# Attention with values and ones in one full-width product, and a rearranged fill order

### What is the reference?

```python
def attn_shortconv_mixer(h, w_in, q_g, k_g, conv_w, w_out, tables):
    proj = h @ w_in
    q, k, v, gate_b, gate_c, conv_in = jnp.split(proj, splits, axis=-1)
    q = apply_axial_rope(rmsnorm(q.reshape(B, S, N_Q_HEADS, HEAD_DIM), q_g), tables)
    k = apply_axial_rope(rmsnorm(k.reshape(B, S, N_KV_HEADS, HEAD_DIM), k_g), tables)
    attn_out = gqa_block_attention(q, k, v)       # softmax(q k / 8) v, no mask
    conv_out = gate_b * dwconv3(gate_c * conv_in, conv_w)
    return jnp.concatenate([attn_out, conv_out], axis=-1) @ w_out
...
x = x + rmsnorm(mix, g[1])
y = conv_ffn(rmsnorm(x, g[2]), ffn_w_up[i], ffn_conv_w[i], ffn_w_down[i])
x = x + rmsnorm(y, g[3])
```

### Which lines change?

The value tile is laid out anew: for each block of 128 keys it holds 64 columns of the first head's values, 64 columns of ones and 64 columns of the second head's values. One product with 128 of these columns gives a head's numerator and its denominator in the two halves of one bank: bank 4 is the first head's, bank 5 the second's. The tile lives in the unused ends of the four weight slots. There are six probability buffers. At a new pair of heads only the first head's product is made in the first turn, the second's in the turn after. VectorE empties each bank in two copies of 64 partitions (none of the numerators for the last pair). In `fill_items` the gates stand between the convolution's inputs, the q items of block 1 come with z of block 0, and the sums `s2` come later.

```diff
-PN = 4
+PN = 6
...
 def fill_items(li):
-    out = [("z", 0, 0), ("q", 1, 0), ("z", 0, 1), ("q", 1, 1), ("z", 0, 2), ("q", 1, 2), ("z", 0, 3), ("q", 1, 3)]
-    out = [it for it in out if it not in LEAD_ITEMS[li]] + [("gb", 0, t) for t in range(4)]
-    out += [("z", 1, t) for t in range(4)] + [("gb", 1, t) for t in range(4)]
-    for c in (2, 3):
+    out = []
+    for c in range(4):
         for t in range(4):
-            out += [("z", c, t), ("q", c, t)]
-        out += [("gb", c, t) for t in range(4)]
+            out.append(("z", c, t))
+            if t:
+                out.append(("gb", c, t - 1))
+            if c != 1:
+                out.append(("q", c or 1, t))
+        out.append(("gb", c, 3))
+    out = [it for it in out if it not in LEAD_ITEMS[li]]
     out += [("o", 0, d) for d in range(8)] + [("o", 1, 0), ("s1", 0)] + [("o", 1, d) for d in range(1, 7)]
-    out += [("s2", 0), ("o", 1, 7), ("o", 2, 0), ("s1", 1)] + [("o", 2, d) for d in range(1, 7)]
-    out += [("s2", 1), ("o", 2, 7)]
+    out += [("o", 1, 7), ("o", 2, 0), ("s1", 1), ("o", 2, 1), ("o", 2, 2), ("s2", 0)]
+    out += [("o", 2, d) for d in range(3, 8)] + [("s2", 1)]
     return out
...
-        self.vT = self.sb("vT", a0 + 4096, S, BF16)
+        self.va = [self.sb("va", woff + k * SLOTB + 4096, 768, BF16) for k in range(4)]
...
-        def values(i):
+        def values(i, heads):
...
-            for k in (kc, kc + 1):
-                pt = self.P[(i + k - kc) % PN]
-                for g in range(2):
-                    pe.mm(self.bank(4, 512, g * 64, g * 64 + 64), self.vT[:, k * 128 + g * 64:k * 128 + g * 64 + 64],
-                          pt[:, g * 512:g * 512 + 512], k == 0, k == 15)
-            for k in (kc, kc + 1):
-                pt = self.P[(i + k - kc) % PN]
-                for g in range(2):
-                    ins = pe.mm(self.bank(5, 512, g * 64, g * 64 + 64), self.ones[:, 0:64],
-                                pt[:, g * 512:g * 512 + 512], k == 0, k == 15)
+            for g in heads:
+                if kc == 0:
+                    self.take([4 + g], ("pv", li, qt, j, g))
+                for k in (kc, kc + 1):
+                    pt = self.P[(i + k - kc) % PN]
+                    o = (k % 4) * 192 + g * 64
+                    ins = pe.mm(self.bank(4 + g), self.va[k // 4][:, o:o + 128], pt[:, g * 512:g * 512 + 512], k == 0, k == 15)
...
                 back = fills(n)
-                values(i)
+                values(i, (0,))
             else:
-                values(i)
+                if i % 16 == 2 and i > 2:
+                    values(i - 2, (1,))
+                values(i, (0, 1))
                 back = fills(n)
...
+    def vec_ones(self, li):
+        dve = self.dv
+        if li:
+            dve.wait_ge(self.mm_done, ("dn", li - 1, 2, 7, 1))
+        for k in range(4):
+            va = self.va[k][:, :].rearrange("p (t c) -> p t c", t=4)
+            ins = dve.memset(va[:, :, 64:128], 1.0)
+        self.vdid(ins, ("vones", li))
...
-            self.vdid(dve.copy(self.den[:, :], self.bank(5)), ("den", li, qt, j))
-            self.vdid(dve.copy(self.num[:, :], self.bank(4)), ("num", li, qt, j), *self.freed(("pv", li, qt, j)))
+            last = (qt, j) == (3, 3)
+            self.vdid(dve.copy(self.den[0:64, :], self.bank(4, 512, 64, 128)), ("den", li, qt, j, 0))
+            if not last:
+                self.vdid(dve.copy(self.num[0:64, :], self.bank(4, 512, 0, 64)), ("num", li, qt, j, 0),
+                          *self.freed(("pv", li, qt, j, 0)))
+            self.vdid(dve.copy(self.den[64:128, :], self.bank(5, 512, 0, 64)), ("den", li, qt, j, 1))
+            if not last:
+                self.vdid(dve.copy(self.num[64:128, :], self.bank(5, 512, 64, 128)), ("num", li, qt, j, 1),
+                          *self.freed(("pv", li, qt, j, 1)))
```

More of the change, by code:

```diff
@@ L335, in weight_items @@
                 out.append((("cz", li, c), "w_in", e, 6144 + 2048 * c, 2048))
+                out.append((("cg", li, c), "w_in", e, 14336 + 1024 * c, 1024))
                 if c > 1:
                     out += [(("q01", li, c), "w_in", e, 2048, 2048), (("q23", li, c), "w_in", e, 4096, 2048)]
-                out.append((("cg", li, c), "w_in", e, 14336 + 1024 * c, 1024))
             for tt in range(4):
@@ L477, in memory @@
         self.convT = self.sb("convT", e0, 4 * S, BF16)
-        self.P = [self.sb("pt", e0 + 16384 + k * 2048, 1024, BF16) for k in range(PN)]
+        self.P = [self.sb("pt", o, 1024, BF16) for o in
+                  [e0 + 16384 + k * 2048 for k in range(4)] + [a0 + 4096, a0 + 6144]]
         self.rsq = [self.sb("rsq", e0 + 24576 + k * 1024, 512, BF16) for k in range(2)]
@@ L1047, in scores @@
             ins.then_inc(self.mm_done.h, self.mm_done.mark(("S", li, i)))
-        def values(i):
+        def values(i, heads):
             qt, j, kc = steps[i]
             pe.wait_ge(self.act_done, ("P", li, i + 1))
-            if kc == 0:
-                self.take([4, 5], ("pv", li, qt, j))
+            if i == 0:
+                pe.wait_ge(self.vec_done, ("vones", li))
             if i in (0, 4, 8, 12):
                 pe.wait_ge(self.act_done, ("vT", li, i // 4))
-            for k in (kc, kc + 1):
-                pt = self.P[(i + k - kc) % PN]
-                for g in range(2):
-                    pe.mm(self.bank(4, 512, g * 64, g * 64 + 64), self.vT[:, k * 128 + g * 64:k * 128 + g * 64 + 64],
-                          pt[:, g * 512:g * 512 + 512], k == 0, k == 15)
-            for k in (kc, kc + 1):
-                pt = self.P[(i + k - kc) % PN]
-                for g in range(2):
-                    ins = pe.mm(self.bank(5, 512, g * 64, g * 64 + 64), self.ones[:, 0:64],
-                                pt[:, g * 512:g * 512 + 512], k == 0, k == 15)
+            for g in heads:
[5 more added lines that the diff above has]
+                    ins = pe.mm(self.bank(4 + g), self.va[k // 4][:, o:o + 128], pt[:, g * 512:g * 512 + 512], k == 0, k == 15)
+            if heads[-1] == 0:
+                return
             ins.then_inc(self.mm_done.h, self.mm_done.mark(("PV", li, i), ("PV", li, i + 1)))
@@ L1458, in act_event @@
             tt = key[1]
-            ins = act.act(self.vT[:, tt * 512:tt * 512 + 512], bk, AF.Copy)
+            act.wait_ge(self.vec_done, ("vones", li))
+            va = self.va[tt][:, :].rearrange("p (t c) -> p t c", t=4)
+            bk = bk.rearrange("p (t c) -> p t c", t=4)
+            for g in range(2):
+                ins = act.act(va[:, :, g * 128:g * 128 + 64], bk[:, :, g * 64:g * 64 + 64], AF.Copy)
             ins.then_inc(self.act_done.h, self.act_done.mark(("vT", li, tt), *self.freed(full)))
@@ L1901, in table_of @@
         return 4 + tt - TABLES[li][0]
+    def vec_ones(self, li):
[6 more added lines that the diff above has]
+        self.vdid(ins, ("vones", li))
     def vec_lead(self, li):
         self.nroot = 0
+        self.vec_ones(li)
         for i, it in enumerate(LEAD_ITEMS[li]):
@@ L2012, in vec_quotient @@
             yield from self.side.until(at + (0 if last else 1 + k))
-            dve.wait_ge(self.vec_done, ("den", li, qt, j))
+            dve.wait_ge(self.vec_done, ("den", li, qt, j, 1))
             a = self.den[:, k * 128:k * 128 + 128]
@@ L2018, in vec_quotient @@
         o = j * S + qt * 512
-        self.vdid(dve.two(self.qT[:, o:o + 512], self.num[:, :], self.den[:, :], ALU.mult), ("att", li, qt, j))
+        if not last:
+            dve.wait_ge(self.vec_done, ("num", li, qt, j, 1))
+            self.vdid(dve.two(self.qT[:, o:o + 512], self.num[:, :], self.den[:, :], ALU.mult), ("att", li, qt, j))
+            return
+        self.vdid(dve.two(self.qT[0:64, o:o + 512], self.bank(4, 512, 0, 64), self.den[0:64, :], ALU.mult),
+                  *self.freed(("pv", li, qt, j, 0)))
+        self.vdid(dve.two(self.qT[64:128, o:o + 512], self.bank(5, 512, 64, 128), self.den[64:128, :], ALU.mult),
+                  ("att", li, qt, j), *self.freed(("pv", li, qt, j, 1)))
     def vec_s1(self, li, tt, at, step):
```

### What did one profiled run look like?

One profiled execution on the slowest core, in us unless ns is written; L12 is line 12 of the kernel. 1 busy time (PEld: TensorE's weight loads), 2 busy tenths in 40 slices (PEclk: granted clock), 3 DMA queues, 4 the chain that ended last, 5 costly groups with the idle time before them and its releaser, 6 DMA issues.

```text
span 3032.7 us, 44060 instructions; the slowest of 8 cores (3019.4 to 3032.7 us)
## 1 busy us (share of the span) xinstructions
PE 2849.6 (94%) x18520; PEld 1602.7 (53%) x18520; DVE 1909.9 (63%) x2431; ACT 1694.1 (56%) x2209; POOL 1320.7 (44%) x1184
## 2 busy tenths in 40 slices
PE   4999988999999999999978999899999999999998
PEld 1333323666665665666633333256666666566665
DVE  4556655838678584847554565767484867858283
ACT  3677775536555555545446777745455655554343
POOL 4302364617455362525252124575362744635152
PEclk8999999999999999999999999999999999999999
DMA  6211323667566564666612022247574655657685
GB/s 164 44 18 32 63 35 63 107 110 114 96 100 111 87 113 80 109 112 105 114 40 49 11 53 49 42 77 123 98 121 84 113 92 100 109 95 143 108 147 104
DMA packets 74742, 268.12 MB, mean 88 GB/s; under 512 B 7984, under 2 KB 9136, under 8 KB 74544
## 3 DMA queue, kind: packets, MB, share of 16 engines
q0 software_dynamic: 61632, 241.20, 47.6%
q1 hardware_dynamic: 12912, 24.10, 2.6%
HBM read 498.05 MB, written 8.39 MB: 167 GB/s over the span
## 4 chain that ended last, share of the span: by engine, by line
PE 69%; DVE 18%; ACT 6%; POOL 3%; DMA 2%; issue 2%; SPq 0%; DVEq 0%; ACTq 0%; POOLq 0%
PE ps L253 69%; DVE tmp L267 8%; DVE hT L267 3%; DVE at L267 2%; ACT tmp L258 1%; ACT pt L259 1%; DMA xT<-xT 1%; DMA w<-w_up 1%; POOL xT L263 1%; POOL at L263 1%; ACT L259 1%; ACT ps L259 1%; DVE ev L267 1%; ACT ps L258 1%; DVE hf L279 1%
## 5 line engine op out<-in xcount | busy, mean ns | idle before, releaser
L253 PE MATMUL ps<-hT,w 128*128 128x344 bf16 (+3 forms) x9536 | 1537.0, 319 | 40.3 <-DVE tmp L267 10.5
L253 PEld LDWEIGHTS ps<-hT,w 128*128 128x128 bf16 x9536 | 916.3, 98 | 627.6 <-issue 54.9
L267 DVE SCALAR_TENSOR_TENSOR tmp<-ps,prm,tmp 128x682 f32<-128x682 f32 (+4 forms) x1056 | 968.4, 927 | 372.7 <-ACT tmp L258 352.7
L258 ACT ACTIVATE tmp<-ps,prm 128x682 f32<-128x682 f32 (+4 forms) x528 | 436.8, 830 | 603.9 <-PE ps L253 598.5
L253 PE MATMUL ps<-act,w 128*128 128x340 bf16 (+7 forms) x4048 | 624.3, 310 | 19.2 <-DVE act L267 14.9
L259 ACT ACTIVATE pt<-ps,cst 128x1024 bf16<-128x1024 f32 x512 | 539.5, 1112 | 167.7 <-PE ps L253 167.6
L253 PEld LDWEIGHTS ps<-act,w 128*128 128x128 bf16 x4048 | 395.6, 98 | 223.4 <-DVE act L267 16.9
L263 POOL TENSOR_TENSOR act<-tmp,tmp 128x682 bf16<-128x682 f32 (+4 forms) x252 | 413.5, 1641 | 171.0 <-ACT tmp L258 169.5
L299 POOL DMA_DIRECT2D w<-w_up x264 | 152.4, 577 | 438.8 <-PE ps L253 397.2
L258 ACT ACTIVATE sqa<-ps 128x340 bf16<-128x340 f32 (+5 forms) x176 | 80.1, 455 | 355.0 <-PE ps L253 354.9
L258 ACT ACTIVATE tmp<-tmp 128x682 f32<-128x682 f32 (+4 forms) x264 | 201.9, 765 | 27.6 <-DVE tmp L267 27.3
(11 more groups left out here) (122 smaller groups left out, 2327.3 us busy)
## 6 DMA issues: line engine op xcount, KB each, us to landing
w<-w_up POOLq DMA_DIRECT2D x264, 512.0 KB, 5.7
w<-w_dn POOLq DMA_DIRECT2D x92, 704.0 KB, 7.2
w<-w_out POOLq DMA_DIRECT2D x32, 512.0 KB, 5.3
w<-w_in POOLq DMA_DIRECT2D x22, 512.0 KB, 6.6
xT<-xT SPq DMA_DIRECT2D x3, 2048.0 KB, 10.1
cos<-cosT SPq DMA_DIRECT2D x13, 256.0 KB, 3.3
wp<-w_pool POOLq DMA_DIRECT2D x6, 512.0 KB, 6.0
wlate<-w_dn POOLq DMA_DIRECT2D x4, 704.0 KB, 13.9
```

Source lines behind the costliest of these rows:

```text
L253: return self.ride(self.e.matmul(out, lhsT, rhs, start=start, stop=stop), last)
L258: return self.ride(self.e.activation(out=out, in_=in_, func=func, scale=scale), last)
L267: return self.ride(self.e.scalar_tensor_tensor(out=out, in0=in0, scalar=scalar, in1=in1, op0=op0, op1=op1), last)
```

### What were the times without the change?

| | us |
|---|---|
| median of 3 executions | 3033.02 (3032.07 to 3347.43) |
| profiled execution | 3034.28 |
| its span, slowest core (7) | 3032.7 |
| PE busy | 2849.6 (94%) |
| DVE busy | 1909.9 (63%) |
| ACT busy | 1694.1 (56%) |
| POOL busy | 1320.7 (44%) |
| PE scores, qT x kT, 1024 products | 161.9 |
| PE values, pt x vT, 1024 products | 161.2 |
| PE ones, pt x ones, 1024 products | 154.5 |
| ACT exponentials, 512 of 1112 ns | 539.5 |

### What happened to the run time?

The kernel now needs 0.6% more time.

The changed kernel takes 3052.23 us (median of 5 executions) against 3038.18 us for the kernel before, measured beside it. The ratio is 1.006, 95% interval 1.0046 to 1.0074: it is slower by 0.6%, where 3002 us was forecast. A median and its ratio can disagree by some us, because the ratio leaves out executions with a die at a lower clock and the median does not.

What follows compares the result with a forecast made beforehand. The prediction took TensorE to bound the attention loops, busy 50.00 of 50 us, with ScalarE's exponentials the next floor. It summed 3033 - 26 (products) - 5 (later sums) to near 3002 us, range 2984 to 3022.

Steps and rivals of the forecast that it cites:

- the products: Attention loops: full-width products take 0.86 us a turn in place of 0.98, about 0.12 us less, 26 us saved.
- the later sums: Both attention loops: they take part of TensorE's wait for hT of GpSimd, 3 us in the first, 2 in the second.
- the 220 turns bound by TensorE: Some 220 of 256 attention turns; the others bound by exponentials or a VectorE and GpSimd chain at the loop's end.
- The copies: End of a head pair: VectorE's four copies, near 2.6 us against 1.3, and the first head's shorter bank wait, together nothing.
- the sooner emptied first bank: First head of a pair: the wait for the emptied bank, 2.9 us in the first loop, becomes shorter.
- its strongest way to the other side: 32 head pairs each show 1.3 us of extra copies on TensorE: 42 us against 31 saved, 3044 us; no separate chance.

Runs made afterwards that it cites:

- the attention part alone: The changed kernel with fill order and weight loads as before, keeping full-width products, six buffers, later second head and four copies: 3050.66 us, ratio 1.0068.

### Why was the prediction wrong?

The prediction was 3002 us, from 26 us saved by the products and 5 us by the later sums; the change made the kernel 0.6% slower.

**The main cause is the four copies of 64 partitions with which VectorE empties the banks of a head pair.** With the attention part alone, four copies made the kernel 0.68% slower than before and two copies of 128 partitions made it 0.84% faster (those two leave the heads' halves unsorted, so the division is not the right one). The difference is 1.52%, 46 us (about 36 to 56 by the intervals), 1.4 us for each of the 32 head pairs. The kernel before, given four copies and nothing else, became 1.06% slower, 32 us (19 to 45). Why the two prices differ stays open; their intervals overlap.

- **The products: right as far as shown.** Values and ones took 0.98 us a turn, the full-width products take 0.87, and the 220 turns bound by TensorE were to give 26 us. With two copies the attention part was 0.84% faster, which is 25 us (16 to 34 by the interval); the six buffers and the later second head are in that number too. That half the products would not halve the time was also right: 315.7 us of busy time for values and ones became 271.2. The Trainium skill, in "TensorEngine Tiling (Array Packing)", section "Key Properties", says that a change of tiling mode drains TensorE. The trace of the kernel before agrees: the ones took 0.53 us until the next full-width product, the values before them 0.45.
- **The copies: the step that failed.** The prediction saw that 2.6 us of copies stand in place of 1.3 (it was 2.87 in place of 1.21), set the sooner emptied first bank against them and counted both together as nothing. The wait for the numerator's bank did stay the same (2.9 us before, 2.8 after). But that was the wrong wait to look at. The cost goes by the queue: behind the copies VectorE has the copy of a fill item, behind that ScalarE has its square, and behind that TensorE has the sum over it. With four copies this chain ended 1.7 us later at the first pair and TensorE stood 2.71 us in place of 0.92. The prediction named fill banks that come free later as its strongest way to the other side, 42 us for 32 pairs, and set it aside; the four copies measured 46. That the two numbers are so near is partly luck: the 42 us are waits alone, one at every pair. In the stretches from 94 to 480 and from 1620 to 1960 us, as the mean of eight cores, TensorE was idle 33.8 and 22.4 us with four copies and 22.2 and 16.8 with two, 17 us more. The rest is the clock and what lies outside these stretches.
- **The clock: not in the prediction.** All eight cores had the wait of 2.71 us. On three of them the clock fell with it: on the slowest core the granted clock was 0.54 over the next 6.55 us, mostly the 1.2 GHz level, and 3.0 us were lost. On the other five the products behind the wait ran at full speed, as they did on every core whose trace has the wait of 0.92 or 1.02 us at this place in the kernels with two copies. In the two stretches, as the mean of eight cores, the clock was 0.971 and 0.969 with four copies and 0.989 and 0.990 with two. On stretches of 386 and 340 us that is an estimated 14 of the 46 us (386 x 0.018 + 340 x 0.021).
- **The later sums: right in what they take away, wrong in the sum.** TensorE's wait for hT of GpSimd (6.3 us in the first loop) went. But the sums now come so late that VectorE's normed writes of hT for one block of tokens run beside GpSimd's adds and squares for the next. One such instruction was held for 9.3 us in the first loop and one for 10.3 us in the second, against a median of 0.75, and TensorE stood 6.9 and 13.7 us. With the adds of GpSimd for the next block held until those writes were done, the kernel ran at a ratio of 1.0006 in place of 1.006: 16 us. The Trainium skill, in "SBUF — State Buffer", section "Who interferes with whom", says that a VectorE instruction with two inputs in SBUF contends with a GpSimd instruction that reads SBUF, and that the order of issue decides which of the two is blocked. The trace agrees in that the two contend: the held instruction reads xT and sinq from SBUF, and GpSimd's instructions read at, xT and evh. It shows more than one blocked turn: the hold of 10.3 us spans nine instructions of GpSimd.
- **The collision is not the main cause**, though it holds the two longest waits of the trace: with the sums put back the changed kernel was still 0.43% slower than before, and the attention part alone, which has no collision, 0.68%.
- **The woven gates** were counted as nothing. With the old sums, the kernel with woven gates ran at 1.0043 (1.0027 to 1.0059) and without at 1.0068 (1.0051 to 1.0085); the intervals overlap a little, so a gain of some 8 us is likely but not shown. They brought new waits for weight loads, 3.9 us in the first loop. The cause of those waits was not tried.

In all, by the ratios: -25 us for the attention part with two copies, +46 for the four copies, and the new fill order at -2 us, which holds 16 us lost to the collision and so some 18 gained by the rest of it. Together +19, and 1.006 is +18. That the two gains would add up, with two copies and no collision, was not run. What the six buffers and the later second head are worth by themselves was not separated.

### What carries over to other kernels?

Before a layout that halves the matmuls, ask how its result leaves PSUM: a copy took as long on 64 partitions as on 128 here, so two heads in two halves of two banks cost twice the copies, and they delay all that stands behind them in VectorE's order. Look for the price in the waits of TensorE for later work of that engine, not for the bank itself, and add what the clock can lose when a wait grows from 1 to near 3 us: here it fell on three cores of eight. When work is moved in time, ask what it will run beside: a wait for GpSimd that was taken away came back as an instruction of VectorE that GpSimd held.

### What did the runs show of the hardware?

- VectorE copies from PSUM to SBUF, 512 columns of f32: 0.69 us on 64 partitions, 0.68 on 128. Those of 128 started 0.60 us apart. Those of 64 started 0.61 us apart where both read and wrote the same halves, and 0.70 to 0.72 us where the half read or written changed, as it does at each of the four copies of the changed kernel. The Trainium skill, in "VectorE: DVE Perf Modes", section "Why `tensor_reduce` can't reduce along partition axis", says that the data streams along the free dimension and that each partition is a lane of its own; the copies agree.
- A VectorE instruction with two SBUF inputs was held not for one instruction of GpSimd but for a run of about nine without a gap, 10.3 us; GpSimd's own took 1.0 to 1.3 us each in that run. Just before it, from 1944.05 to 1948.66 us, they took 1.5 to 1.7 us each while three hT instructions of VectorE took 4.50 us, 1.5 each.
- The same wait of TensorE does not always cost clock. After 2.71 us in the attention part with four copies the clock fell on three cores of eight; after 2.37 us in the kernel before with four copies it fell on one of the six cores whose traces have that wait; and after 3.02 us in the changed kernel the clock was 1.00 from 125.13 to 131.00 us.
